# Output projection by token tiles, layer norm in 512-column blocks, queries head by head, scan outputs turned inside the next group's steps

**Profiler page.** The page is one execution under the profiler, slowest core; times in us unless marked ns, Lnnn a source line. Parts: engine busy times, 40 slices in busy tenths (PEclk is TensorE's granted clock), DMA queues, the critical chain, the costliest instruction groups (busy, mean ns, idle before and its releaser), DMA issues.

```text
span 3636.0 us, 33108 instructions
## 1 busy us (share of the span) xinstructions
PE 2911.1 (80%) x10631; PEld 1816.6 (50%) x10631; DVE 2172.2 (60%) x3251; ACT 393.8 (11%) x951; POOL 977.5 (27%) x752
## 2 busy tenths in 40 slices
PE   4899999999999999998789997665565655556555
PEld 1585555556888887445678845542222222222222
DVE  1236767676997122655640013796878778886675
ACT  0121222222000000002310000010000000000000
POOL 0000111111000001001100000377666566666552
PEclk7899999999999999999899998877768677777777
DMA  9335666667444442103324543899999999999997
GB/s 410 150 118 209 225 229 225 241 223 265 172 173 174 150 155 93 35 23 108 103 99 151 207 162 118 342 407 417 422 422 421 421 421 422 385 421 422 421 422 304
DMA packets 146743, 935.09 MB, mean 257 GB/s; under 512 B 35295, under 2 KB 35584, under 8 KB 38356
## 3 DMA queue, kind: packets, MB, share of 16 engines
q0 software_dynamic: 92384, 652.43, 44.2%
q1 hardware_dynamic: 54264, 281.52, 21.1%
HBM read 906.51 MB, written 27.36 MB: 257 GB/s over the span
## 4 chain that ended last, share of the span: by engine, by line
PE 57%; DMA 21%; DVE 10%; issue 6%; POOL 5%; DVEq 0%; ACT 0%; SPq 0%; PEld 0%; POOLq 0%; ACTq 0%; PEldq 0%
PE bank L534 25%; PE bank L595 15%; DMA arena<-peer_v_in,arena 15%; POOL arena L1801 5%; PE bank L865 4%; DMA arena<-peer_u_in,arena 3%; PE bank L831 3%; DMA arena<-w_ada_in 3%; DVE arena L1637 2%; PE bank L710 2%; PE bank L784 1%; DVE arena L1658 1%; PE bank L740 1%; PE bank L733 1%; PE bank L720 1%
## 5 line engine op out<-in xcount | busy, mean ns | idle before, releaser
L865 PE MATMUL bank<-arena 128*128 128x512 f32 x992 | 700.9, 873 | 517.7 <-DMA arena<-peer_v_in,arena 488.2
L534 PE MATMUL bank<-arena 128*128 128x256 f32 x4608 | 1008.4, 381 | 9.2 <-DMA arena<-w_branch_in 5.1
L534 PEld LDWEIGHTS bank<-arena 128*128 128x128 f32 x4608 | 876.2, 191 | 131.2 <-issue 8.7
L865 PEld LDWEIGHTS bank<-arena 128*128 128x128 f32 x992 | 270.4, 286 | 947.5 <-issue 902.7
L1637 DVE CUSTOM_DVE_ANT_0 arena<-arena 128x2048 f32<-128x2048 f32 x256 | 587.0, 2293 | 246.4 <-DMA arena<-peer_u_in,arena 223.5
L1801 POOL DMA_INDIRECT arena<-peer_u_in,arena x256 | 387.0, 1512 | 776.4 <-issue 548.5
L595 PE MATMUL bank<-arena 128*128 128x512 f32 (+1 forms) x1536 | 556.3, 522 | 0.0
L1801 POOL DMA_INDIRECT arena<-peer_v_in,arena x256 | 440.4, 1720 | 163.4 <-issue 74.0
L595 PEld LDWEIGHTS bank<-arena 128*128 128x128 f32 x1536 | 290.7, 190 | 258.8 <-issue 241.8
L1658 DVE SCALAR_TENSOR_TENSOR arena<-arena 128x2048 f32<-128x2048 f32 x130 | 305.7, 2352 | 41.4 <-DMA arena<-peer_v_in,arena 37.3
L1260 DVE CUSTOM_DVE_ANT_0 arena<-arena 128x2048 f32<-128x2048 f32 x64 | 146.6, 2290 | 138.8 <-DMA arena<-w_ada_in 138.8
(11 more groups left out here) (253 smaller groups left out, 2235.8 us busy)
## 6 DMA issues: line engine op xcount, KB each, us to landing
arena<-w_in_in SPq DMA_DIRECT2D x144, 1024.0 KB, 4.8
arena<-w_ada_in POOLq DMA_DIRECT2D x64, 1024.0 KB, 5.1
arena<-w_ada_in SPq DMA_DIRECT2D x16, 2048.0 KB, 17.2
arena<-w_branch_in SPq DMA_DIRECT2D x32, 1024.0 KB, 4.8
rec_scr<-arena POOLq DMA_DIRECT2D x16, 1024.0 KB, 4.6
arena<-rec_scr POOLq DMA_DIRECT2D x16, 1024.0 KB, 7.4
arena<-w_out_in SPq DMA_DIRECT2D x8, 2048.0 KB, 8.2
arena<-w_q_in SPq DMA_DIRECT2D x16, 1024.0 KB, 8.1
```

What stands on the lines that cost most here:

```text
L534: m = mm(bank[b][:, 0:SEQ], wring[:, slot, k, :], src[:, k, 0:SEQ], start=(k == 0), stop=(k == KT - 1))
L865: m = mm(bank[4 * t + j][:, :], diag[:, d % 8, :], ring[buffer[n]][:, j * N1:(j + 1) * N1], start=(d == 0 or d == last_pe[0] + 1), stop=(d ...
```

**Timings so far.**

- time before, median of three: 3638.99 us (3635.89 to 3639.49)
- profiled execution: its time, its span: 3637.51 us, 3636.0 us
- busy share of the span: PE 80%, VectorE 60%, ScalarE 11%, GpSimd 27%
- chain that ended last, by engine: PE 57%, DMA 21%, DVE 10%, issue 6%, POOL 5%
- HBM traffic, mean over the span: 935.09 MB, 257 GB/s
- the same in 40 slices of 90.9 us, slices 26 to 40: 342 407 417 422 422 421 421 421 422 385 421 422 421 422 304 GB/s
- VectorE instructions of the scan on 128x128: 343 ns (state), 344 ns (input of a step), 282 ns (norm)

**Reference program.**

```python
# 16 heads, two directions, chunks of 64 tokens: a recurrent state per head
s_new = s * exp(g_last) + k_tail.T @ v_new              # scan; o = q @ s + attn @ v_new
o = (rms_norm(o_dn) * silu(z)).reshape(b, n, 2048)
merged = gates[..., :D] * (o @ w_pa) + gates[..., D:] * (y_hy @ w_ph)
mix = merged @ w_out                                    # 2048 x 2048
x_new = layer_norm(ALPHA * x + g1 * mix, ln1_g, ln1_b)
h2 = x_new * (1 + sc2) + sh2
q = (h2 @ wq).reshape(t, 8, 2, 128)                     # 8 heads, 2 halves
s = einsum('thpd,hpkd->thpk', q, subkeys)               # scores against 128 keys
top_s, top_i = top_k(s, 16)                             # per half, then the best 16 of 256 pairs
act = gelu(einsum('tkd,td->tk', u_tab[idx], h2))        # rows of 2048 from two tables in HBM
y = einsum('tk,tkd->td', gate * act, v_tab[idx])        # 128 rows of each table per token
out = layer_norm(ALPHA * x_new + g2 * y, ln2_g, ln2_b)
```

**Modification.** The product of the output projection goes token tile by token tile: for each of the two tiles, four blocks of 512 columns, each in one of two PSUM banks in turn. The weights are read twice, in 16 transfers of 2 MB. Residual and statistics follow each block; normalisation and modulation go by blocks of 512, and each block is transposed when it is ready. The subkeys and the first four query weights are fetched within the output projection. Queries and scores go by single heads, and the first choice of experts covers one head (`choices`); the other choices and the sum of the first tile stand elsewhere in the gather loop (`between`). In the scan, norm, transposes and gate product of group n happen in steps 0 to 3 of group n+1, into other columns of PSUM; those of the last group happen within the branch projections, which start with the Hyena branch. The loads of the scan wait for the products of the group, no longer for its gated outputs. The four groups are unrolled.

```diff
+        def out_at(grp, u, t):
+
+            return bank[4 + u][:, t * P:(t + 1) * P] if grp == 3 else bank[2 * u + t][:, (3 - t) * P:(4 - t) * P]
...
+        choices = [(0, 0, 1), (0, 1, 1)] + [(p_ // 4, 2 * (p_ % 4), 2) for p_ in range(1, PH)]
+        chosen_at = {t_ * PH + h_: p_ for p_, (t_, h0_, n_) in enumerate(choices) for h_ in range(h0_, h0_ + n_)}
...
-                sp.wait_ge(sem("o_merged"), 5 + 4 * (grp - 1))
+                sp.wait_ge(sem("av_ready"), 16 * (grp - 1))
                 inverses_in(grp)
...
-            with sp.Fori(0, 4) as i:
-                for s in range(4):
-                    sp.wait_ge(sem("q_proj"), 1 + i * 4 + s)
-                    sp.dma_start(wring[:, s], a["w_q"][bass.ds(i * 4 + s, 1)].rearrange("o p k n -> p (o k) n")
-                                 ).then_inc(sem(f"slot_in{s}"), 16)
+            for use in range(2, 16):
+                if use == 10:
+                    sp.dma_start(subk, a["subkeys"]).then_inc(sem("subk_in"), 16)
+                    for c in range(4):
+                        sp.dma_start(wring[:, c], a["w_q"][c]).then_inc(sem(f"slot_in{c}"), 16)
+                sp.wait_ge(sem("wo_used"), 1 + use)
+                sp.dma_start(wo_ring[:, use % 2], a["w_out"][use % 8]).then_inc(sem(f"wo_in{use % 2}"), 16)
+            for c in range(4, 16):
+                sp.wait_ge(sem("q_proj"), 4 + c - 3)
+                sp.dma_start(wring[:, c % 4], a["w_q"][c]).then_inc(sem(f"slot_in{c % 4}"), 16)
...
+            def turn_out(grp, u):
+                pe.wait_ge(sem("o_normed"), grp * 8 + (2 * u + 2))
+                for t in range(2):
+                    m = nc.tensor.transpose(out_at(grp, u, t), o_acc[:, 2 * u + t, :], const("ident"))
+                m.then_inc(sem("o_turned"), 1)
...
+                            if g == 3 and grp:
+                                turn_out(grp - 1, u)
...
-                                pe.wait_ge(sem("o_merged"), 5 + grp * 4)
+                                if grp:
+                                    pe.wait_ge(sem("o_added"), grp * 32)
...
-
             pe.sem_inc(sem("br_proj"), 4)
+
+            def branches(i, s):
+                weights_in(s, i + 24)
+                pe.wait_ge(sem("br_used"), 1 + i * 4 + s)
...
+
+            pe.wait_ge(sem("o_added"), 4 * 32)
+            branches(0, 0)
+            for u in range(4):
+                turn_out(3, u)
+            branches(0, 1)
             pe.wait_ge(sem("o_merged"), 5 + 16)
-            with pe.Fori(0, 8) as i:
+            branches(0, 2)
+            branches(0, 3)
...
                 for s in range(4):
-                    weights_in(s, i + 24)
-
-                    pe.wait_ge(sem("br_used"), 1 + i * 4 + s)
-                    wide(s, s, (zsT, yhT)[s % 2]).then_inc(sem("br_proj"), 1)
...
-                for s in range(2):
-                    pe.wait_ge(sem(f"wo_in{s}"), i * 16 + 16)
-                    if s == 0:
-                        pe.wait_ge(sem("mix_added"), 1 + 2 * i)
-                    for t in range(2):
+            for t in range(2):
+                for cb in range(4):
+                    n = 4 * t + cb
+                    if n >= 2:
+                        pe.wait_ge(sem("mix_scaled"), n - 1)
+                    for s in range(2):
+                        pe.wait_ge(sem(f"wo_in{s}"), n * 16 + 16)
                         for k in range(8):
-                            m = mm(bank[4 + t][:, :], gT[:, s * 8 + k, t * P:(t + 1) * P], wo_ring[:, s, k, :],
+                            m = mm(bank[4 + n % 2][:, :], gT[:, s * 8 + k, t * P:(t + 1) * P], wo_ring[:, s, k, :],
...
+                        m.then_inc(sem("wo_used"), 1)
 
...
-                pe.wait_ge(sem("h2_done"), t + 1)
...
+                    pe.wait_ge(sem("h2_done"), 4 * t + kq + 1)
...
-            with pe.Fori(0, 4) as i:
-                for s in range(4):
...
+            for h in range(PH):
+                for c in (2 * h, 2 * h + 1):
...
+                        pe.wait_ge(sem("q_copied"), c - 3)
...
+            def squares(grp, u):
+                act.wait_ge(sem("o_added"), grp * 32 + (24 + 4 + u + 1))
+                for t in range(2):
+                    af(o_sq, o_acc[:, 2 * u + t, :], ACT.Square, accum_out=o_ss[:, 2 * u + t:2 * u + t + 1]
+                       ).then_inc(sem("o_ss"), 1)
+                    act.wait_ge(sem("o_ss"), grp * 9 + (2 * u + t + 1))
...
+                    if grp and g < 2:
+                        squares(grp - 1, 2 * g)
+                        squares(grp - 1, 2 * g + 1)
+                        if g == 1:
+                            deviations(grp - 1)
...
             q_evac(0)
             exps(0)
             q_evac(1)
+            q_evac(2)
             exps(1)
+            q_evac(3)
             gelus(0)
-            q_evac(2)
-            q_evac(3)
+            for h in range(4, PH):
+                q_evac(h)
...
             dve.wait_ge(sem("hpads"), 2)
-            with dve.Fori(0, 2) as i:
+            def normalize_out(grp):
+                dve.wait_ge(sem("o_ss"), grp * 9 + 9)
+                v.reciprocal(o_ss, o_ss).then_inc(sem("o_rstd"), 1)
+                dve.wait_ge(sem("o_rstd"), grp + 1)
+                for u in range(4):
...
+                        ts(oa, oa, o_ss[:, 2 * u + t:2 * u + t + 1], None, ALU.mult).then_inc(sem("o_normed"), 1)
+
+            def merge_out(grp, u):
+                dve.wait_ge(sem("o_turned"), 1 + grp * 4 + (u + 1))
+                z_ = zsT[:, 4 * grp + u, :].rearrange("p (c n) -> p c n", c=NCH)
+                for t, zz in ((0, z_[:, 0::3, :]), (1, z_[:, 1:3, :])):
+                    m = stt(zz, out_at(grp, u, t).rearrange("p (c n) -> p c n", c=2), dn_nw[:, 0:1], zz,
...
+                            if g == 3 and grp:
+                                merge_out(grp - 1, u)
...
+                        if g == 1 and grp:
+                            normalize_out(grp - 1)
+            normalize_out(3)
+            for u in range(4):
+                merge_out(3, u)
...
+                    dve.wait_ge(sem("br_proj"), 4 + i * 4 + j + 1)
+                    g2_ = gT[:, bass.ds(i * 2 + (j + 16), 1), :]
+                    tt(g2_, bank[j][:, 0:SEQ].unsqueeze(1), g2_, ALU.mult).then_inc(sem("br_used"), 1)
...
+                    g1_, g2_ = gT[:, bass.ds(i * 2 + j, 1), :], gT[:, bass.ds(i * 2 + (j + 16), 1), :]
+                    dve.wait_ge(sem("br_proj"), 4 + i * 4 + 2 + j + 1)
+                    tt(g1_, bank[2 + j][:, 0:SEQ].unsqueeze(1), g1_, ALU.mult).then_inc(sem("br_used"), 1)
+                    dve.wait_ge(sem("br_used"), 4 + i * 4 + 2 + j + 1)
+                    tt(g1_, g1_, g2_, ALU.add).then_inc(sem("merged"), 1)
...
-                standardize(0, t, xn[:, t, :])
-                tt(h2[:, t, :], xn[:, t, :], mods[:, 2, :], ALU.mult).then_inc(sem("h2_scaled"), 1)
-                dve.wait_ge(sem("h2_scaled"), 2 + t)
-                tt(h2[:, t, :], h2[:, t, :], mods[:, 1, :], ALU.add).then_inc(sem("h2_done"), 1)
+                for cb in range(4):
+                    n, at = 4 * t + cb, slice(cb * N1, (cb + 1) * N1)
+                    x = xn[:, t, at]
+                    dve.wait_ge(sem("wo_used"), 2 + 2 * n + 2)
+                    tt(tmp_m[:, n % 2, :], bank[4 + n % 2][:, :], mods[:, 0, at], ALU.mult).then_inc(sem("mix_scaled"), 1)
+                    dve.wait_ge(sem("mix_scaled"), n + 1)
+                    stt(x, x, ALPHA, tmp_m[:, n % 2, :], ALU.mult, ALU.add).then_inc(sem("mix_added"), 1)
+                    dve.wait_ge(sem("mix_added"), 1 + n + 1)
+                    m = v.bn_stats(stats[:, t, 6 * cb:6 * cb + 6], x)
+                chain(m)
+                v.bn_aggr(aggr[:, t, :], stats[:, t, :]).then_inc(sem("var_done"), 1)
+                dve.wait_ge(sem("std_done"), t + 1)
+                chain(v.reciprocal(rstd[:, t:t + 1], rstd[:, t:t + 1]))
+                for cb in range(4):
+                    at = slice(cb * N1, (cb + 1) * N1)
+                    x, y = xn[:, t, at], h2[:, t, at]
+                    chain(ts(x, x, aggr[:, t, 0:1], rstd[:, t:t + 1], ALU.subtract, ALU.mult))
+                    tt(y, x, mods[:, 2, at], ALU.mult).then_inc(sem("h2_scaled"), 1)
+                    dve.wait_ge(sem("h2_scaled"), 1 + 4 * t + cb + 1)
+                    tt(y, y, mods[:, 1, at], ALU.add).then_inc(sem("h2_done"), 1)
...
+                t, h0, nh = choices[p]
+                candidates(t, h0, nh)
+                choose(t, h0, nh)
...
-            between = {(0, 8): lambda: pick_lists(1), (0, 12): lambda: pick_pairs(1),
-                       (PH + 1, 4): lambda: residual_sum(0), (PH + 1, 10): lambda: residual_norm(0)}
-            for p in range(2, PH):
-                between[2 * p - 3, 6 if p != 6 else 13] = lambda p=p: pick_lists(p)
-                between[2 * p - 3, 12 if p != 6 else 15] = lambda p=p: pick_pairs(p)
+            between = {(0, 5): lambda: pick_lists(1), (0, 8): lambda: pick_pairs(1),
```

(186 more changed lines are left out.)

46 lines of the change are left out of this document (10 added, 36 removed).

**Outcome.** Change in run time: -1.5%.

The changed kernel takes 3586.3 us (median of four, 3582.76 to 3590.05); the kernel before beside it 3639.24 us. The ratio is 0.9852, 95% interval 0.984 to 0.9865: 53 us or 1.5% faster. The profiled execution has a span of 3583.7 us against 3636.0 us, 52.3 us less. The forecast was 40 us.

A forecast was written before the change was run, and what follows sets the result against it. DMA was taken to bound the kernel from the first gather on. Savings ahead of it, 8 + 9 - 6 + 9 + 14 + 8 = 42 us, less 7 and plus 5 in the gather, gave 40 us: 3599 us, between 3577 and 3624.

The forecast's parts named there:

- first step: Gather to the end: DMA bounds these 1343 us at some 420 GB/s, so savings before the first gather reach the end nearly whole.
- The scan: 17 us forecast: Scan up to the branches: 17 us shorter, from 8 us at group gaps and 9 us before the branches.
- the work that moves into the next group: Scan's three group gaps of about 9 us: 2 to 3 us kept at each, 8 us saved in all.
- the earlier start of the branches: From the scan's last update to the branches: 9 of 18 us go; Hyena weights and the last sum's wait remain.
- 5 us from VectorE's rows: Scan steps: moved work still costs VectorE eight norms of 282 ns and eight products of 344 ns, 5 us.
- The output projection: 6 us slower forecast: Output projection: doubled weight traffic makes it 6 us slower, partly paid for by freed gaps between column blocks.
- arithmetic of two slots: Output projection: 2 MB lands in 8.2 us, TensorE uses it in 7, so a use takes 7.6 us.
- the delay of one use: Output projection: the 5 MB fetched within it delay one use, counted within the 6 us slower.
- The norm: 9 us forecast: From the output projection's last columns to the queries: about 9 of 26 us go, first tile hidden, second in blocks.
- Queries and choice: 14 and 8 us forecast: Queries before the first gather: 27.89 us become 14, saving 14; choosing for one head saves 8 more.
- The gather: 2 us longer forecast: Gather: more query weights share its bandwidth, 7 us back; the slice at 385 GB/s may win 5.
- The forecast of a slower kernel at 3653 us: Output projection: doubled weight traffic stalls TensorE at 11 us a use, 54 us over the figure; chance of slower 0.05.

**Why the prediction was right, and where its sizes were off.**

The main cause of the gain is that the stages ahead of the gather of expert rows are one serial chain, and that chain became 51 us shorter: the first gather starts at 2241.42 instead of 2292.60 us. The gather itself hardly changed. It took 1343.4 us before and 1342.3 after, and 1341.7 to 1345.9 us in four kernels that carried parts of the change, at some 420 GB/s over most of its length. The kernel with the scan's part alone was 27.3 us faster, the kernel with everything else alone 25.8; each has an interval of some 6 us either way, and their sum of 53.1 agrees with the whole gain of 52.9 us. The prediction's first step, that DMA bounds the gather and what is saved ahead of it reaches the end, was right. Its sum fell short by 12 us (40 forecast, 52.3 in the traces), which is the scan's miss: the misses of the other stages, one to five us each, cancel, and that is luck.

**The scan: 17 us forecast, 29.0 measured.** This is the term that was most off. The prediction priced the work that moves into the next group (8 us over three group ends) and the earlier start of the branches (9 us). It gave nothing for the loop that the change writes out. Writing out the loop alone, with no work moved, took the kernel from 3641.19 to 3629.64 us and the scan from 209.8 to 199.2 us. The other 18.4 us, by subtraction, are the moved work and the reordered branches together. They are close to the 17 forecast for them only because two misses offset each other: up to the scan's last product the changed kernel is 12.4 us shorter than the one with the loop alone written out (175.1 against 187.5 us; 8 forecast), and from there to the branches 6.1 us shorter (5.6 against 11.6; 9 forecast). Of the loop's 10.6 us, 2.0 went at the loop's jump and 1.3 at a group end where a table load of ScalarE is gone. The steps of the second and third group took 1.1 and 1.7 us less; there a register operation of 57 ns is gone ahead of each of VectorE's state updates, and what each cause is worth within the steps wasn't separated. The Trainium skill, Runtime: NRT & Kernel Launch, section Instruction fetch mechanics, says that a taken branch whose target isn't in the current window of two pages stalls the fetch of instructions, and gives this as one reason why kernels prefer unrolling. The 2.02 us at the loop's jump fit it, though no row here shows what fills them, and they are only a fifth of what the loop cost here.

**The moved work isn't free.** The first group of the changed scan has none and takes 40.5 us, the next two take 46.4 and 45.4. So 5 to 6 us of norms, squares and products are paid in the steps; the prediction had 5 us from VectorE's rows and the squares beside them. What is won is the pause of 8.5 to 10.5 us at the group's end. TensorE's granted clock in the scan was 0.88 to 0.94 before and 0.96 to 1.00 after, where TensorE no longer stops at the group ends; behind each pause the first eight products had taken 2.08 instead of 1.17 us.

**The output projection: 6 us slower forecast, 11.1 measured.** The arithmetic of two slots was right: a use, one half of 2 MB, took 7.6 us in the undisturbed part (2066.20 to 2126.74 us holds eight), with 7.1 us of products and 7.9 us of landing. By this pace the projection would only have been as long as before, for the waits between column blocks go. The loss is at the eleventh use, whose weights are issued behind the 5 MB of subkeys and query weights. From 2126.74 to 2150.95 us two uses took 24.2 us, 9.1 more than the pace, and the next products took 9.52 instead of 7.12 us, TensorE having stood idle; the granted clock was 0.86 there. These 11.5 us account for the loss. The two other kernels with this projection waited as long at the same use (17.4 and 17.8 us, here 16.9) and took 134.7 and 130.6 us for the projection. The prediction had put the delay of one use into its 6 us, too small; a kernel without that fetch wasn't run.

**The norm: 9 us forecast, 13.3 measured.** The first tile's norm, 9.3 us of the chain before, is hidden, which is the forecast. Blocks of 512 also let the transposes follow each block, and the prediction left that out: of 3.69 us for sixteen before, only the last four are still to come (1.13 us in the chain).

**Projection and norm together win nothing alone.** The kernel with these two parts alone took 3641.06 us, ratio 1.0001 (0.9992 to 1.0011): 14 us lost in the projection, 13 won behind it. So what the part outside the scan gains comes from the queries and the choices by single heads. In the trace of the kernel with that part alone the first gather comes 19.9 us earlier: 11.4 at the queries, 6.1 at the choice, 13.2 at the norm, less 10.1 lost in the projection and 0.8 ahead of it. The 25.8 us by the medians are more since the profiled execution before, at 3637.51 us, lies 3.7 us under the median that the kernel is compared with.

**Queries and choice: 14 and 8 us forecast, 12.7 and 6.1 measured.** Both were priced as halves. Half of the query products took 15.76 us and not half of 27.89; the granted clock was 0.90 in this stage, 1.00 before. VectorE's steps of the choice went from 16.1 to 10.0 us, not to 8: an instruction over 256 elements took 0.42 us where one over 512 took 0.69. GpSimd's 3.7 us between these steps and the first gather are the same before and after.

**The gather: 2 us longer forecast, 1.1 shorter measured.** Both terms came, the second somewhat larger. Nine of the sixteen transfers of query weights are issued at or behind the first gather, where six were before; 3 MB more are 7 us at 420 GB/s, as forecast. The slice of 385 GB/s is gone, and the mean rate from the first gather to the end is 411 instead of 408 GB/s, which gives back about 8 us (an estimate from these two rates), 5 forecast.

The forecast of a slower kernel at 3653 us needed 11 us a use in the projection. Only one pair of the sixteen uses came to that (24.2 us for two).

**What to carry to other kernels.**

Ahead of a stage bound by bandwidth, a serial chain can be priced stage by stage and the savings added: here the stages' differences make up the 51 us by which that stage starts earlier. Measure the parts by their stages as well as by the whole time; intervals of 6 us on two halves can't tell whether they add up to a microsecond. A loop written out is a change by itself and needs its own term; look for register operations, table loads and the jump in the loop's rows, however small the step beside them seems. A transfer issued into a ring that lands no faster than it is used up delays the ring, here by 9.1 us for 5 MB and by another 2.4 in the products behind the wait.

**What was not expected of the hardware.**

A loop whose operands have addresses from a register showed one register operation of 57 ns on VectorE ahead of each instruction with such an operand (192 of them at one line), and ScalarE loaded its tables four times in four groups, 1283 ns each, where the written-out code does it once. In the Trainium skill, ScalarE: Activation LUTs, section What ACT_TABLE_LOAD costs, the load has the same 1283 ns, with a drain of 1380 ns beside it. No such drain shows here: with the loop written out the load starts at 1707.27 us, 0.02 us after the instruction before it, and the square root 1.30 us later.
